# The per-layer embedding gate of a two-block transformer: three of four weight units by one level of Strassen's scheme

**Profiler page.** How to read it: one execution, slowest core, us unless ns; L and a number is a source line. 1 busy time by engine, 2 the same in 40 slices (tenths; PEclk the granted TensorE clock), 3 DMA queues, 4 the chain that set the end, 5 groups by cost and what they waited for, 6 DMA issues and landing times.

```text
span 2981.9 us, 31520 instructions
## 1 busy us (share of the span) xinstructions
PE 2914.0 (98%) x12296; PEld 1856.4 (62%) x12296; DVE 1363.4 (46%) x2249; ACT 600.1 (20%) x1033; POOL 913.5 (31%) x731
## 2 busy tenths in 40 slices
PE   9999999999999999999989999999999999999999
PEld 7865464333468754643323588888664445888887
DVE  6733543333446435442444554442574464644442
ACT  2035322000210263230001400001212351300000
POOL 5500022554134010225551144443210102254442
PEclk9999999999999999999999999999999999999999
DMA  5211125999522101249997222222221111222220
GB/s 192 85 71 43 43 92 201 390 390 394 232 76 94 71 29 57 71 159 388 376 365 320 85 85 85 85 99 88 96 77 57 65 48 57 85 85 85 85 99 29
DMA packets 84197, 412.72 MB, mean 138 GB/s; under 512 B 27604, under 2 KB 30080, under 8 KB 37584
## 3 DMA queue, kind: packets, MB, share of 16 engines
q1 hardware_dynamic: 57664, 387.57, 34.4%
q0 software_dynamic: 26384, 23.12, 2.4%
HBM read 513.31 MB, written 31.46 MB: 183 GB/s over the span
## 4 chain that ended last, share of the span: by engine, by line
PE 91%; DVE 4%; DMA 3%; issue 1%; ACT 1%; SPq 0%; POOL 0%; DVEq 0%; ACTq 0%
PE PS L1135 38%; PE PS L1067 9%; PE PS L631 8%; PE PS L1089 5%; PE PS L616 5%; PE PS L709 4%; PE PS L589 4%; PE PS L1308 4%; DMA ring<-in_experts_gu 3%; PE PS L864 1%; PE PS L548 1%; PE PS L804 1%; PE PS L921 1%; PE PS L992 1%; PE PS L930 1%
## 5 line engine op out<-in xcount | busy, mean ns | idle before, releaser
L3155 POOL TENSOR_TENSOR ATT<-ring 128x512 f32<-128x512 f32 (+1 forms) x97 | 126.8, 1308 | 1178.9 <-PE PS L1135 624.4
L1135 PE MATMUL PS<-G,ATT 128*128 128x256 f32 x1344 | 317.8, 379 | 0.0
L1135 PE MATMUL PS<-HT,ring 128*128 128x256 f32 x1376 | 313.8, 379 | 0.8 <-DVE BIG L1537 0.8
L1135 PE MATMUL PS<-G,ring 128*128 128x256 f32 x1216 | 287.6, 379 | 0.0
L1135 PEld LDWEIGHTS PS<-HT,ring 128*128 128x128 f32 x1376 | 261.2, 190 | 39.5 <-issue 2.4
L1135 PEld LDWEIGHTS PS<-G,ATT 128*128 128x128 f32 x1344 | 255.4, 190 | 36.0 <-issue 1.2
L631 PE MATMUL PS<-HT,ring 128*128 128x512 f32 x576 | 263.3, 600 | 0.0
L1135 PEld LDWEIGHTS PS<-G,ring 128*128 128x128 f32 x1216 | 231.0, 190 | 31.4
L2868 ACT ACTIVATE TMP<-PS 128x256 f32<-128x256 f32 x91 | 35.0, 384 | 1049.1 <-PE PS L1135 931.9
L1067 PE MATMUL PS<-ring,G 128*64 128x512 f32 x1024 | 228.8, 596 | 9.4 <-DMA ring<-in_experts_gu 8.6
L631 PEld LDWEIGHTS PS<-HT,ring 128*128 128x128 f32 x576 | 104.5, 190 | 127.4 <-issue 120.9
(11 more groups left out here) (385 smaller groups left out, 4291.0 us busy)
## 6 DMA issues: line engine op xcount, KB each, us to landing
ring<-in_stream SPq DMA_DIRECT2D x163, 1024.0 KB
ring<-in_experts_gu SPq DMA_DIRECT2D x128, 1024.0 KB
ring<-in_experts_down SPq DMA_DIRECT2D x64, 1024.0 KB
G<-expert_rows SPq DMA_DIRECT2D x8, 1024.0 KB, 7.6
h_tokens<-G POOLq DMA_DIRECT2D x4, 1024.0 KB, 4.5
G<-h_tokens,ATT POOLq DMA_INDIRECT x156
XT<-in_xT SPq DMA_DIRECT2D x1, 1024.0 KB, 8.5
G<-in_pT POOLq DMA_DIRECT2D x2, 512.0 KB, 6.2
```

Of the source, the lines that this page charges most:

```text
L1135: mm = pe.matmul(product(g, name), x[:, k * P:(k + 1) * P], y[:, k, :], start=first and k == 0 and name in opening, stop=last and k == h - ...
L3155: pool.tensor_tensor(a["S1"], a["A21"], a["A22"], ALU.add)\
```

**Old kernel.**

- time, median of 3: 2982.49 us
- span of the profiled execution: 2981.9 us
- TensorE matmul busy: 2914.0 us, 98%
- VectorE busy: 1363.4 us, 46%
- ScalarE busy: 600.1 us, 20%
- GpSimd busy: 913.5 us, 31%
- matmuls of the gate (L1308) on the chain that ended last: 4%
- granted TensorE clock, all 40 slices: 9 tenths or more

**Task.**

```python
for i in range(DEPTH):                       # DEPTH = 2
    ...                                      # attention, w_o, residual
    x = x + hierarchical_moe(rmsnorm(x, g_ffn[i]), ...)
    ple_gate = jax.nn.sigmoid(rmsnorm(x, g_ple[i]) @ w_ple_gate[i])
    x = x + (p[i] @ w_ple[i]) * ple_gate
return rmsnorm(x, g_final)                   # then the second block
```

**Patch.** The first unit of the gate stays plain, but each input tile is used for both output tiles before the next input tile. The other three units are stored as four blocks each and run as seven products. VectorE makes four sums of input blocks, interleaved with the additions of squares, in a part of BIG. GpSimd makes the sums of weight blocks once the expert rows are combined. The matmul for the norm moves from the second unit's third tile to ahead of product P3 of the first quartered unit. VectorE assembles each unit's two tiles from its products, multiplies them by RSTD, and after the sigmoid multiplies in place in G instead of through TMP. The first unit of the FFN no longer waits for the last gate group's tiles.

```diff
+        def gate_blocks():
+            t = [sum_tiles(BIGF[:, (4 + i) * D:(5 + i) * D], 4) for i in range(4)]
+            return {"B11": HP[:, 0:4, 0:NH], "B12": HP[:, 0:4, NH:S], "B21": HP[:, 4:8, 0:NH], "B22": HP[:, 4:8, NH:S],
+                    "T1": t[0], "T2": t[1], "T3": t[2], "T4": t[3]}
...
-            def new_group(first=None):
+            def new_group(first=None, behind=0):
...
-                n = g if first is not None else g - 1
+                n = g - behind if first is not None else g - 1
...
+            def layer_gate(L):
+                t0 = next_sums(4)
+                w = unit().rearrange("p (k c) -> p k c", k=KD)
+                t = now.count("lin_ready")
+                for k in range(KD):
+                    pe.wait_ge(Q["raw_ready"], now.next("raw_ready", (2, 0)[k] if k < 2 else 1))
+                    tiles = [pe.matmul(PS[:, (t + m) % 2, :], w[:, k, m * P:(m + 1) * P], HP[:, k, :], start=k == 0,
+                                       stop=k == KD - 1) for m in range(2)]
+                for mm in tiles:
+                    mm.then_inc(Q["lin_ready"], now.inc("lin_ready"))
+                unit_used("lin_ready")
+                at[f"gate{L}"] = (len(at["items"]), len(at["groups"]))
+                def gate_sum(name):
+                    if name == "P3":
+                        norm_sum(KD)
+                quartered_unit(t0, 1, gate_sum, blocks=gate_blocks())
+                drained("lin_ready")
+                drained("gate_ready")
+                for n in range(2):
+                    quartered_unit(t0, blocks=gate_blocks())
+                pe.wait_ge(Q["tile_done"], 2 * (len(at["groups"]) - 1))
...
-                for m in range(KD):
-                    if m % 2 == 0:
-                        w = unit().rearrange("p (k c) -> p k c", k=KD)
-                    name = ("lin_ready", "gate_ready")[m % 2]
-                    ps = opened[name]()
-                    for k in range(KD):
-                        ...
-                        mm = pe.matmul(ps, w[:, k, m % 2 * P:(m % 2 + 1) * P], HP[:, k, :], start=k == 0,
-                                       stop=k == KD - 1)
-                        if m == 2 and k == 1:
-                            late_sum()
...
+                layer_gate(L)
```

VectorE, and below it GpSimd:

```diff
-                for k in range(KD):
+                v.wait_ge(Q["raw_ready"], now.next("raw_ready", KD))
+                for i in range(4):
+                    input_sums(gate_blocks(), slice(i, i + 1))
                     sum_square()
+                    sum_square()
...
+                for n in range(KD // 2):
+                    if n == 0:
+                        ple_gate(0)
+                        ple_gate(1)
+                    else:
+                        quarter_sums(at[f"gate{L}"][1] + n - 1, GF[:, 2 * n * S:(2 * n + 2) * S])
+                        ple_scale(2 * n)
+                        ple_scale(2 * n + 1)
+                    ple_add(2 * n)
+                    ple_add(2 * n + 1)
+                    for k in (2 * n, 2 * n + 1):
                         if L == LAYERS - 1:
-                            sum_square_two(n)
+                            sum_square_two(k)
                         else:
                             sum_square()
...
+                pool.wait_ge(Q["comb_ready"], (L + 1) * TT)
+                weight_sums(at[f"gate{L}"][0], at[f"gate{L}"][0] + 3)
```

More of the change, by code:

```diff
@@ L122, in layer_units @@
         u[n] = quartered(w_in, 0, D, 256 * n)
-    return u + cut(w_a, 512) + cut(w_b, 512) + output_units(w_o) + cut(w_ple, 1024) + cut(w_ple_gate, 256)
+    return u + cut(w_a, 512) + cut(w_b, 512) + output_units(w_o) + cut(w_ple, 1024) + [unit_of(w_ple_gate, 0, D, 0, 256)] \
+        + [quartered(w_ple_gate, 0, D, 256 * n) for n in range(1, 4)]
 def mixer_units(w_in, w_uq, w_uk, w_uv, w_a, w_b, w_o):
@@ L283, in build_program @@
                  "gate_scaled rf_ready sum2_ready x1_sum late_sum rtok_sum rtok_ready xp_ready pool_step unit_done wsum_ready t_ready hidden_ready m1_ready silu_done tile_done toep_landed "
-                 "pl_landed gain_landed x_low x_high x_landed pos_landed pos2_landed lam_exp rows_zeroed widx_ready tab_ready quads_ready quad_rows x_blocks warm_ready z_store part_done edge_sq edge_tile xsq_ready xsq_used res_scaled res_sum x_0 x_1 w_0 w_1 w_2 gates_scaled roped").split()
+                 "pl_landed gain_landed x_low x_high x_landed pos_landed pos2_landed lam_exp rows_zeroed widx_ready tab_ready quads_ready quad_rows x_blocks warm_ready z_store part_done edge_sq edge_tile xsq_ready xsq_used res_scaled res_sum x_0 x_1 w_0 w_1 w_2 gates_scaled roped ple_scaled").split()
         Q = {n: ctx.enter_context(nc.semaphore(n)) for n in names}
@@ L571, in first_unit @@
                 unit_used("lin_ready")
[L573 to L577, removed]
             def project(w, nk, width, rhs, ring_name, m=P, h_wait=False, late=None):
@@ L673, in input_sum_wait, with quartered_unit @@
                     pe.wait_ge(Q["t_ready"], t0 + ("P5", "P6", "P7", "P4").index(name) + 1)
-            def quartered_unit(t0, first=None, hook=lambda name: None, src=HT):
+            def quartered_unit(t0, first=None, hook=lambda name: None, src=HT, blocks=None):
                 w = unit()
@@ L679, in quartered_unit @@
                 g = new_group(first)
-                b = input_blocks(src)
+                b = blocks or input_blocks(src)
                 for name in EARLY + LATE:
@@ L1178, in ffn @@
                     w = unit()
-                    u, g = new_item([st["unit"]]), new_group(None if i else 0)
+                    u, g = new_item([st["unit"]]), new_group(None if i else 0, 1 - f)
                     if i == 0:
@@ L1299, in _ @@
                 moe(L)
-                for m in range(KD):
-                    if m % 2 == 0:
-                        w = unit().rearrange("p (k c) -> p k c", k=KD)
-                    name = ("lin_ready", "gate_ready")[m % 2]
-                    ps = opened[name]()
-                    for k in range(KD):
-                        if m == 0:
-                            pe.wait_ge(Q["raw_ready"], now.next("raw_ready", (2, 0)[k] if k < 2 else 1))
-                        mm = pe.matmul(ps, w[:, k, m % 2 * P:(m % 2 + 1) * P], HP[:, k, :], start=k == 0,
-                                       stop=k == KD - 1)
-                        if m == 2 and k == 1:
-                            late_sum()
-                    mm.then_inc(Q[name], now.inc(name))
-                    if m % 2:
-                        unit_used("gate_ready")
+                layer_gate(L)
             ffn(0)
@@ L2330, in _, with ple_scale @@
                 moe(L)
-                for k in range(KD):
+                v.wait_ge(Q["raw_ready"], now.next("raw_ready", KD))
+                for i in range(4):
+                    input_sums(gate_blocks(), slice(i, i + 1))
                     sum_square()
-                now.skip("raw_ready", KD)
+                    sum_square()
                 at[f"ple{L}"] = now.count("lin_free")
-                v.wait_ge(Q["rstd_ready"], now.next("rstd_ready"))
+                rstd_wait()
                 begin_sum("x_ready")
                 def ple_gate(k):
-                    ps, free = (lin_take(), "lin_free") if k % 2 == 0 else (gate_tile(), "gate_free")
+                    ps = lin_take()
                     v.wait_ge(*now.prev())
-                    v.tensor_tensor(G[:, k, :], ps, RSTD[:, :], ALU.mult).then_inc(Q[free], now.inc(free))
+                    v.tensor_tensor(G[:, k, :], ps, RSTD[:, :], ALU.mult).then_inc(Q["lin_free"], now.inc("lin_free"))
+                def ple_scale(k):
+                    v.wait_ge(*now.prev())
+                    v.tensor_tensor(G[:, k, :], G[:, k, :], RSTD[:, :], ALU.mult)\
+                        .then_inc(Q["ple_scaled"], now.inc("ple_scaled"))
                 def ple_add(k):
@@ L2345, in ple_add @@
                     v.wait_ge(*now.prev())
-                    v.tensor_tensor(TMP[:, 0, :], HT[:, k, :], G[:, k, :], ALU.mult)\
+                    v.tensor_tensor(G[:, k, :], HT[:, k, :], G[:, k, :], ALU.mult)\
                         .then_inc(Q["dve_step"], now.inc("dve_step"))
                     v.wait_ge(*now.prev())
-                    v.tensor_tensor(XT[:, k, :], XT[:, k, :], TMP[:, 0, :], ALU.add)\
+                    v.tensor_tensor(XT[:, k, :], XT[:, k, :], G[:, k, :], ALU.add)\
                         .then_inc(Q["x_ready"], now.inc("x_ready"))
[L2352 to L2357, removed]
+                for n in range(KD // 2):
[9 more added lines that the diff above has]
+                    for k in (2 * n, 2 * n + 1):
                         if L == LAYERS - 1:
-                            sum_square_two(n)
+                            sum_square_two(k)
                         else:
@@ L2578, in inverse_root @@
                 act.activation(dst, dst, ACT.Exp, scale=-0.5).then_inc(Q[name], now.inc(name))
```

(18 more changed lines are left out.)

**Outcome.** Run time stayed within half a per cent, up by 0.16%.

The changed kernel took 2987.46 us (median of 21 runs, 2983.47 to 2992.38); the kernel before took 2982.93 us (median of 21, 2980.42 to 2985.63). The ratio is 1.0016 (95% interval 1.0010 to 1.0021): slower, by 4.5 us in the medians. The forecast was 2972.9 us, range 2970.5 to 2977.0.

What follows compares the result with a forecast made beforehand. The prediction took TensorE to bound the kernel where the change acts. From 2982.5 us it took 10.4 us of saved products less about 0.8 us of waits, giving 2972.9 us, range 2970.5 to 2977.0 us.

Steps and rivals of the forecast that it cites:

- The saving on TensorE: Gate's quartered units: each gives back 1.7 us of TensorE work, 10.4 us for three units in each of two layers.
- The start of the stage: Gate's start: last square added near 16.5 us, TensorE asks at 17.3 us; 0 to 1.5 us of wait a layer.
- The loop of units: Gate's units: VectorE needs 9 to 10 us per unit, less than the 12.1 us of TensorE.
- The tail: Gate's end: VectorE's about 8.5 us until the last raw tile stays hidden behind 10.4 us of next-stage work.
- The other way out: Both layers: GpSimd's weight sums or squares over 5 us late, stalls exceed 10.4 us, about 2985 us; chance of slower 0.04.

**Why the prediction was wrong.**

**The main cause.** The matmuls were saved, but the change put VectorE on TensorE's path, and GpSimd's sums of weight blocks, which now run beside it, stretch its operations: an addition of squares from 0.69 to as much as 1.57 us, an input sum from 1.23 to 2.18 us. The number that shows it: with VectorE adding the squares ahead of the input sums, and with GpSimd's sums in layer 1's gate and for the FFN's first quartered unit cut to four columns (which leaves out most of those sums), the kernel took 2973.96 us, ratio 0.9962 (0.9948 to 0.9975), with all products and all of VectorE's work in place. As changed it took 2987.46 us, ratio 1.0016, and with the squares moved alone 2979.19 us, ratio 0.9993.

**The saving on TensorE: right, slightly too large.** The forecast was 1.7 us for each quartered unit, 10.4 us in all. Measured, a plain unit takes 13.73 us and seven products 12.09 us: 1.64 us a unit, 9.8 us in all.

**The start of the stage: the step that failed first.** The forecast had the last square added about 0.8 us before TensorE asks for the sum, and allowed 0 to 1.5 us of wait a layer. The waits were 3.0 and 2.6 us. In layer 1 the last square was added 19.9 us behind the gate's first matmul, and 16.5 us was the forecast. The term that was too small is the eight operations on squares: 7.9 us, and 5.5 in the forecast, which took each at the undisturbed 0.69 us. VectorE's start came 0.6 us later (4.8 us, not 4.2), and gaps between its operations, put at nothing, were 1.0 us. The input sums were 0.6 us less than forecast (6.2 against 6.8 us), at 1.71 us each. That 1.71 us was not "at most", as the forecast read it, but the mean of two operations of the kernel before, and the longer one ran beside a sum of GpSimd's that started at 1695.50 us:

```profile
1693.13 1.23 DVE L2096 TENSOR_TENSOR G<-HT,G 128x1024 f32<-128x1024 f32 x1
...
1695.65 2.20 DVE L2096 TENSOR_TENSOR G<-HT,G 128x1024 f32<-128x1024 f32 x1
```

So the slowing stood in a row that the forecast used; it was named only as the unlikely way out. Beside GpSimd the first copy took 0.95 to 1.30 us instead of 0.43, additions up to 1.57 us and input sums up to 2.18 us. With GpSimd's gate sums cut to four columns in layer 1, VectorE's order unchanged, that layer's wait vanished. Adding the squares first removed it in both layers and brought the kernel to 2979.19 us, ratio 0.9993 (0.9984 to 1.0002). Mending either one, the order or the overlap, is enough to remove the wait in layer 1, so it took both to make it.

**The loop of units: too little VectorE time.** The forecast gave VectorE 9 to 10 us a unit against TensorE's 12.1 us. In layer 1, where each tile has two sums of squares, VectorE took 12.2 us from one unit to the next even with GpSimd out of the way (1661.67 to 1673.88 us): 7.5 us to combine, scale and add, 1.5 us of waiting for ScalarE's tiles and squares, and 3.1 us for four additions. Without the 1.5 us and the second pair of additions it would be 9.1 us, so these two look like what the forecast missed; it does not list its terms. With no slack, every delay lasts: as changed the last two steps took 12.8 and 14.8 us, the second because four additions took 5.72 us beside GpSimd. In layer 0, with one sum of squares for each tile, VectorE began its last combination only 0.7 us behind the last product.

**The tail: the step whose failure cost most.** The forecast counted 8.5 us from the end of the last product to the last input tile of the next stage, and found it hidden behind 10.4 us of work on six ready tiles. The length was right, 8.2 us from where VectorE begins to combine. But the count assumed that VectorE is free when the product ends, and in layer 1 it was 6.1 us late (1679.4 to 1685.5 us). The seventh tile is ready 6.8 us after VectorE begins and TensorE asks for it after 10.4, so 3.7 us of lateness are hidden and the rest is TensorE's wait. That holds in all six profiles with the changed gate:

| what the kernel does in layer 1 | VectorE late by, us | plain unit waits, us |
|---|---|---|
| as changed | 6.1 | 2.4 |
| squares first | 8.0 | 4.3 |
| second sum of squares cut to four columns | 4.6 | 0.9 |
| both of these | 6.4 | 2.7 |
| GpSimd's gate sums cut to four columns | 5.6 | 1.9 |
| squares first, GpSimd's sums for the gate and the FFN's first quartered unit cut | 2.7 | 0 |

As changed, a later unit waited 1.9 us too, and one stretch behind ran at a low clock: 6.5 us in the FFN's first three stretches (2.70 + 2.07 + 1.75). With the squares first they lost 6.1 us; with the second sum of squares cut as well 4.4 us (2977.46 us in all, ratio 0.9985, 0.9976 to 0.9994), since even a four-column addition took 1.04 us beside GpSimd and 0.16 us alone; with GpSimd's sums cut instead 1.6 us. So both have a part, and with the squares first GpSimd's is the larger: 4.5 us against 1.7. The double sums make the loop too tight to take a delay, and GpSimd makes the delay: in layer 0, with GpSimd's sums but one sum of squares for each tile, VectorE was 0.7 us late (2.2 us with the squares first) and TensorE did not wait.

**The account.** Saved 2 x 4.9 = 9.8 us. Lost in layer 0's gate 3.2 us (4.9 less the 1.7 us that came out), in layer 1's gate 4.4 us, at the handoff to the FFN 6.5 us: 14.1 us. The net loss is 4.3 us, and the medians differ by 4.5 us.

**The other way out.** The prediction did name it: both engines slow each other and the stalls exceed the saving, about 2985 us. It gave 0.04 to a time over 0.2% slower; the ratio 1.0016 falls into the class within 0.2%, which had 0.07. It set the bar at GpSimd's results or the squares being over 5 us late in each layer. GpSimd's own results never held up TensorE; the squares were 3 us late at most, and the rest came through VectorE's lag at the handoff.

**The lower clock: an amplifier, not the cause.** Behind layer 1's wait of 2.6 us the granted clock of the next 4.2 us was 0.62, between the levels of 2.4 and 1.2 GHz as a mean, and TensorE spent 1.6 us more on the norm's matmul and one product; the FFN's stretch of 5.21 us had 0.67 and cost 1.75 us. Together that is 3.4 of the 14.1 us. The Trainium skill, "TensorE: Matmul & The Clock Gate", Part 1, says that the clock is set by how busy the array has been recently; that agrees with falls that come behind gaps. A gap did not always bring one: behind layer 0's wait of 3.0 us and the FFN's of 2.4 us the granted clock stayed at 1.00. Why is open. In the fastest run, with no wait at the norm or in the plain unit, the clock of the plain unit was 1.00.

**How GpSimd holds VectorE up.** Additions of two SBUF tiles grew from 0.69 to 1.57 us, by less than the 1.3 to 1.6 us of one GpSimd operation, while the combining operations, with one input in PSUM, kept their 0.42 us even beside GpSimd. The Trainium skill, "SBUF — State Buffer", section "SBUF: two separate sides", calls the port pair that VectorE and GpSimd share "an exclusive lock, not a bandwidth split": whichever of the two starts first, a VectorE operation with two SBUF inputs or a GpSimd operation that reads SBUF, has it for the whole instruction. These lengths agree with it.

**What stays open.** The fastest run leaves out most of some of GpSimd's sums. A kernel that keeps them all and moves them out of VectorE's way was not tried, so how much of the 9.8 us can be had with a right result beyond the 2979.19 us is not shown. It narrowed the sums for the gate and for the FFN's first quartered unit together, so what each of the two gives there is open as well. Ahead of the FFN's second quartered unit 1.4 us of wait stayed even in the fastest run; there the tiles of the plain unit wait for VectorE, which first makes the input sums beside GpSimd's.

**What to carry to other kernels.**

Before an engine's work is cut, count the engines that have to feed it over one step of the loop, with their waits on each other, at the lengths they have beside each other and not alone: here VectorE had 12.2 us of chain for 12.1 us of TensorE, and nothing left for GpSimd's sums. Where two engines that hold each other up must both work, order the one on the path so that what TensorE asks for first is made first; here that alone was worth 7 to 8 us (2987.46 to 2979.19 us, ratios 1.0016 and 0.9993). Where one row of a profile shows operations of one shape at different lengths, look at each of them: the mean of 1.71 us hid one of 1.23 and one of 2.20 us. A lag that is hidden in one stage is paid in the next, so read the first units of the following stage too.

**What the runs showed of the hardware that was not expected.**

- The delay by GpSimd comes once for each operation and hardly depends on its size: a VectorE addition of 128x4 took 0.16 us alone and 1.04 us beside GpSimd, one of 128x512 took 0.69 and up to 1.77 us. GpSimd slows as well: 1.27 us alone, up to 2.14 us for the same operation.
- VectorE operations of 128x256 with one operand in PSUM kept 0.42 us beside GpSimd, while a copy of 128x512 from SBUF to SBUF grew from 0.43 to as much as 1.48 us.
- After gaps of similar length TensorE's granted clock sometimes fell and sometimes did not. The windows of the kernel after show the end of the wait of 3.0 us in layer 0 (802.3 to 805.3 us) and what followed (its clock stayed, and so did the pace), layer 1's stretch behind its wait of 2.6 us, and the FFN's behind 1.9 us (columns: stretch and us, busy of TensorE, its weight loads, VectorE, ScalarE, GpSimd with their counts, granted clock, DMA share, GB/s):

```profile
804.00:807.00 3.00, 1.71 (x6) 1.18 (x7) 1.04 (x2) 0.57 (x1) 0.00 (x0) 1.00 0.01 3
...
1644.06:1648.29 4.23, 4.23 (x10) 2.79 (x11) 0.69 (x1) 2.10 (x3) 0.00 (x0) 0.62 0.00 0
1711.67:1716.88 5.21, 5.21 (x16) 4.29 (x17) 3.49 (x7) 1.37 (x2) 3.26 (x3) 0.67 0.41 173
```

With the second sum of squares cut in layer 1, which leaves layer 0 as it was, a wait of 2.7 us in layer 0 was followed by a low clock: 0.72 over the 6 us that hold both (803 to 809 us). So the fall does not belong to one place in the program. The changed kernel's times also spread more, 8.9 us from lowest to highest against 5.2 us before; its fastest run had a mean granted clock of 0.999 and its slowest 0.994, which suggests the clock as the reason and does not show it.
